# Page gathers ahead of the first columns' load, and the wait for the constants at the first modulation sum

### Which function is being tuned?

```python
shift, scale, gate = jnp.split(silu(c) @ w_ada + b_ada, 3, axis=-1)
h = rms_norm(x, norm_g) * (1 + scale[:, None]) + shift[:, None]
a_q, a_kv, ..., c_silu = split_columns(h @ w_in)
...
a_all = jnp.concatenate([gather_pages(cache_a), P['a_rows']], axis=1)
k_cmp, v_cmp, e_pos, ks_blk, vs_blk = nsa_keyside(a_all, ...)
...
return x + gate[:, None] * (mixed @ w_out)
```

### What was edited?

On GpSimd the 16 gathers are issued before the load of `wf`, and no longer behind the wait for the bias rows and their store. On TensorE the wait for `s_con` moves from ahead of the first tile to the first sum, and to the first sum of squares.

```diff
@@ gpsimd
-            pool.dma_start(wf[:, :], I["w_first"]).then_inc(s_wf, 16)
-
-            pool.wait_ge(b_ev, 5)
-            pool.dma_start(d_rows, btmp[:, :]).then_inc(b_out, 16)
             pool.wait_ge(idx_ok, 1)
             for i in range(NPG):
                 gather(raw[:, i * 512:(i + 1) * 512], I["pool_cmp"], i, s_cmp[i // 4])
+            pool.dma_start(wf[:, :], I["w_first"]).then_inc(s_wf, 16)
+
+            pool.wait_ge(b_ev, 5)
+            pool.dma_start(d_rows, btmp[:, :]).then_inc(b_out, 16)
             pool.wait_ge(b_out, 16)
@@ tensor, ada_sum(i, b)
+                if i == 0:
+                    pe.wait_ge(s_con, 32)
                 pe.wait_ge(ad_ev, i + 1)
@@ tensor, x_squares(k)
                 pe.wait_ge(sq_ok, k + 1)
+                if k == 0:
+                    pe.wait_ge(s_con, 32)
@@ tensor
             pe.wait_ge(cpad_ok, 1)
-            pe.wait_ge(s_con, 32)
```

More of the change, by code:

```diff
@@ L447, in gather @@
                 pool.indirect_dma_start(out=out, out_offset=None, in_=table, in_offset=bass.IndirectOffsetOnAxis(ap=idx[:, i:i + 1], axis=0)).then_inc(s, 16)
+            pool.wait_ge(idx_ok, 1)
+            for i in range(NPG):
+                gather(raw[:, i * 512:(i + 1) * 512], I["pool_cmp"], i, s_cmp[i // 4])
             pool.dma_start(wf[:, :], I["w_first"]).then_inc(s_wf, 16)
@@ L452, in _ @@
             pool.dma_start(d_rows, btmp[:, :]).then_inc(b_out, 16)
-            pool.wait_ge(idx_ok, 1)
-            for i in range(NPG):
-                gather(raw[:, i * 512:(i + 1) * 512], I["pool_cmp"], i, s_cmp[i // 4])
             pool.wait_ge(b_out, 16)
```

### Where does the old version spend its time?

The page is one execution under the profiler, slowest core; times in us unless marked ns, Lnnn a source line. Parts: engine busy times, 40 slices in busy tenths (PEclk is TensorE's granted clock), DMA queues, the critical chain, the costliest instruction groups (busy, mean ns, idle before and its releaser), DMA issues.

```text
span 816.9 us, 7383 instructions; the slowest of 8 cores (776.3 to 816.9 us)
## 1 busy us (share of the span) xinstructions
PE 680.3 (83%) x3112; PEld 411.6 (50%) x3112; DVE 312.8 (38%) x478; ACT 91.2 (11%) x232; POOL 83.1 (10%) x113
## 2 busy tenths in 40 slices
PE   0257767699883999998998799989999677899997
PEld 0023312246673886686787588723333224589332
DVE  0000064040000024999399999920026258400112
ACT  0012120001100012000120110111110014110000
POOL 1000006100800000000007000232000200000000
PEclk9759967699886999999999799999999899775999
DMA  9999996930399411135628321399899935550783
GB/s 279 323 332 323 336 315 179 330 117 1 53 77 293 140 67 56 53 106 194 272 57 295 115 108 54 111 300 336 304 300 306 318 130 181 216 222 7 237 313 115
DMA packets 25680, 160.74 MB, mean 197 GB/s; under 512 B 4309, under 2 KB 4517, under 8 KB 8831
## 3 DMA queue, kind: packets, MB, share of 16 engines
q1 hardware_dynamic: 18864, 135.86, 48.7%
q0 software_dynamic: 5776, 23.21, 11.3%
q10 hardware_dynamic: 1008, 1.20, 0.6%
HBM read 158.93 MB, written 4.17 MB: 200 GB/s over the span
## 4 chain that ended last, share of the span: by engine, by line
PE 62%; DMA 20%; another core or an unknown queue 12%; DVE 3%; ACT 1%; SPq 1%; issue 0%; POOL 0%; DVEq 0%; ACTq 0%
PE bank L746 21%; DMA ring<-in_stream 18%; PE bank L783 12%; PE bank L952 7%; PE bank L624 4%; PE bank L541 3%; PE bank L929 2%; DMA sbias<-bias_rows 1%; PE bank L569 1%; PE bank L551 1%; PE bank L933 1%; PE bank L656 1%; DVE SP L1215 1%; PE bank L940 1%; PE bank L576 1%
## 5 line engine op out<-in xcount | busy, mean ns | idle before, releaser
L746 PE MATMUL bank<-hT,ring 128*128 128x258 f32 x832 | 189.0, 384 | 4.2 <-issue 3.4
L746 PEld LDWEIGHTS bank<-hT,ring 128*128 128x128 f32 x832 | 157.2, 191 | 34.5 <-issue 9.9
L541 PE MATMUL bank<-ring,cpad 128*32 128x512 f32 x384 | 59.5, 713 | 65.7 <-DMA ring<-in_stream 36.8
L783 PE MATMUL bank<-ring,hT 128*68 128x512 f32 (+1 forms) x256 | 111.8, 593 | 2.7 <-DMA ring<-in_stream 2.7
L1350 DVE MAX8 st<-wrk 16x8 f32<-16x2052 f32 x32 | 73.2, 2287 | 1.1
L1351 DVE MATCH_REPLACE8 wrk<-st,wrk 16x2052 f32<-16x2052 f32 x32 | 72.6, 2270 | 0.0
L783 PEld LDWEIGHTS bank<-ring,hT 128*68 128x68 f32 (+1 forms) x256 | 35.5, 142 | 72.1 <-issue 67.3
L624 PE MATMUL bank<-xt,ring 128*128 128x256 f32 x256 | 61.9, 406 | 4.3 <-issue 4.3
L624 PEld LDWEIGHTS bank<-xt,ring 128*128 128x128 f32 x256 | 52.8, 206 | 13.6 <-issue 5.0
L541 PEld LDWEIGHTS bank<-ring,cpad 128*32 128x32 f32 x384 | 10.2, 121 | 89.3 <-DMA ring<-in_stream 45.7
L952 PE MATMUL bank<-ring,siluT 128*68 128x512 f32 x128 | 55.1, 592 | 0.0
(11 more groups left out here) (336 smaller groups left out, 607.7 us busy)
## 6 DMA issues: line engine op xcount, KB each, us to landing
ring<-in_stream SPq DMA_DIRECT2D x125, 1024.0 KB, 6.9
hT<-in_xT SPq DMA_DIRECT2D x4, 1032.0 KB, 35.7
wf<-in_w_first POOLq DMA_DIRECT2D x1, 3808.0 KB, 27.1
bias_repeated<-bias_rows POOLq DMA_DIRECT2D x1, 1728.0 KB, 28.9
bias<-bias_repeated POOLq DMA_DIRECT2D x12, 128.0 KB, 9.0
out_win_old<-in_win_rows POOLq DMA_DIRECT2D x1, 1016.0 KB
xres<-in_x_own POOLq DMA_DIRECT2D x1, 544.0 KB, 6.4
out_y<-yrow SPq DMA_DIRECT2D x4, 136.0 KB
```

The lines of the kernel that those rows point to most:

```text
L541: last = mm(b[r:r + 32, 0:512], cpad[:, 32 * k:32 * k + 32], w[:, x * 512:(x + 1) * 512], start=(q == 0), stop=(q == 3), tile_position=(0, r))
L746: last = mm(bank[b0 + f][:, 0:HALF], w[:, k * P:(k + 1) * P], hT3[:, k, halves[f]], start=(k == 0), stop=(k == KD - 1))
L783: last = mm(bank[2 + c % 2][0:n, 0:512], hT3[:, k, TT - n:TT], w[:, x * 512:(x + 1) * 512], start=(k == 0), stop=(k == KD - 1))
```

### How fast was the old version?

| | |
|---|---|
| time, median of 3 runs | 814.77 us (811.7 to 816.69) |
| time of the profiled execution | 818.68 us |
| its span on core 7, the slowest | 816.9 us |
| spans of cores 0 to 6 | 776.3, 789.3, 790.6, 787.1, 790.9, 814.8, 784.7 us |
| TensorE busy on core 7 | 680.3 us (83%) |
| load of `wf` on core 7: issued, landed after | 4.05 us, 27.1 us |
| gathers into `raw` on core 7: first and last issue, time to landing | 126.7 us, 145.4 us, 11.0 us |
| index for the gathers ready on core 7 (VectorE, line 1219) | 12.0 us |
| tile 27 done by TensorE on core 7 | 136.5 us |

### What did the forecast say?

Transfers were taken to limit the kernel up to the sum after the sixth weight chunk. For core 7, +12.5 (later tiles) - 11.8 (stall gone) - 2 (less contention) gave about -1 us: 814 us predicted, range 802 to 826.

### Faster or slower?

New time over old: 1.0318, so slower.

The changed kernel took 840.07 us (median; 835.8 to 840.1 in the executions that count), the kernel before 813.24 us beside it: ratio 1.0318, 95% interval 1.0221 to 1.0414. It is slower by 3%, outside the predicted range.

A forecast was written before the change was run, and what follows sets the result against it.

The forecast's parts named there:

- The moved wait is worth nothing: First stream tiles: starting TensorE before the constants land gains 0 us, as the fourth tile still lands at 48.8 us.
- The gathers' 4.2 MB delay the saturated stretch by 12.5 us: Early transfer-limited stretch: gathers issued at about 12 us make every stream tile up to the bias rows 12.5 us later.
- mostly idle: From 15 us to the sum after the sixth weight chunk: TensorE mostly idle, DMA engines 0.97 to 1.00 busy.
- TensorE's 11.8 us stall on two cores: At ScalarE's seventh partial copy (150.2 us), cores 5 and 7: stuck behind the gathers, so moving them saves 11.8 us.
- The sum is -1 us for the slowest core: Whole kernel on core 7: +12.5 - 11.8 - 2, about -1 us.
- The 1 to 3 us for the last four tiles: Stretch the gathers leave, 127 to 157 us: less contention for the last four tiles gives 1 to 3 us more.
- The other cores lose about 9 us and end near 800 us, below core 7: Cores with little such stall: they lose about 9 us, end near 800 us and stay below core 7.
- The stages behind 200 us keep their times: Stages behind 200 us: unstated assumption that their durations do not change; no term in the sum.
- a stall that stays: ScalarE's unexplained wait is not the gathers' doing: about 826 us; slower by over 1% had chance 0.24.

### Why was the prediction wrong?

The forecast was 814 us, no change; measured were 840 us, 3.2% slower.

**The moved wait is worth nothing: right.** TensorE stood until 24.3 us for the constants, but the fourth tile behind `hT` decides. With that move alone the kernel ran at 0.9986 (0.9945 to 1.0027) of the time before, and the fourth tile landed at 49.8 us.

**The gathers' 4.2 MB delay the saturated stretch by 12.5 us: right, and the size held.** The bias rows began at 125 us instead of 115 us on the slowest core, and 9 to 15 us later on each core. One reading behind it was off: TensorE was not mostly idle there, but busy 13.6 and 12.7 of 20 us in the two windows from 80 to 120 us of the kernel before; the tiles still set the pace. With the gathers issued under the bias rows instead, they began at 112 to 114 us, and the kernel took 809 us where the changed one took 818 us.

**TensorE's 11.8 us stall on two cores, behind a late ScalarE copy at about 150 us, goes, since it hangs on the gathers: right.** It went when the gathers moved, and came back with 24.1 us of unexplained ScalarE wait on the same two cores when they were issued a second time at the old place. What inside the gathers holds ScalarE up was not tried.

**The sum is -1 us for the slowest core: the step that was partly wrong even at the same clock.** It let a gain at 200 us run through to the end. The 1 to 3 us for the last four tiles were 1.2 us on core 7 (14.5 instead of 15.7 us between its last two copies of partial sums). With the gathers alone moved, core 7 reached the compress matmuls 3 us earlier than with the wait alone moved (201.3 and 204.3 us), but then waited 15.1 instead of 8.1 us for a stream tile that came at about 253 us either way. Where the clock stayed up, the whole change cost 0.5% (818.2 against 816.0 us, 1.0002 to 1.0101); the gathers alone cost 1% where it was lowered in both kernels (848.4 against 841.2 us).

**The other cores lose about 9 us and end near 800 us, below core 7: wrong.** Cores 0 to 4 and 6 lost 2 to 9 us up to the compress matmuls, but cores 0 to 3 ended at 822.6 to 838.2 us and core 7 at 813.4 us. Cores 0, 1 and 3 got a stream tile of the compress matmuls late, at 250 to 254 us, as cores 5 and 7 had before (257 to 258 us); in later runs of the changed kernel it was core 1, or cores 5 and 7. All of cores 0 to 3 ran at the lower clock behind it. What decides which cores get that tile late was not tried.

**The stages behind 200 us keep their times: the unstated step that failed, and the main cause.** The sum took every later duration from the trace before, with its granted clock of 1.00. In the changed kernel six of eight cores were granted 0.81 from about 205 to 370 us. The key and value stage of the slowest core took 255.5 instead of 237.0 us, 18.5 us of the 21.3 us between the two profiled spans; with the full clock the same stage of the changed kernel took 240.8 us, so about 15 us of them go with the clock. In the same execution the two cores that kept the full clock ended at 785.9 and 795.9 us. Run again beside the kernel before, the changed kernel took 837.9 against 814.5 us, again with 0.81 on six cores; on another chip, with the full clock, it took 818.2 against 816.0 us. The strongest way that the forecast had named to a slower time, a stall that stays, was not what happened.

**What brings the lower clock is open, and so is whether the change has a part in it.** Twice the changed kernel had 0.81 for 170 us on six cores and was 3% slower than the kernel before beside it; in the second of these cases the kernel before had a lower mean clock too (0.870 to 0.897), mostly on cores that do not decide its time. At another time on that same chip the kernel before took 841 us with the clock lowered on all cores, and on a second chip neither kernel had it. The chip of the first measurement is not on record, so chip, time and change are not told apart. That it comes because all cores now reach the dense matmuls within 4 us of each other was a theory: it can't be enough alone, since the changed kernel and the one with the gathers under the bias rows had their cores in step with the full clock on that second chip. That it needs the cores in step and something of the chip at that time remains possible. The runs meant to tell (cores in step without the early bytes, and early bytes with two cores set back) were timed when neither kernel, or the kernel before too, had a lowered clock.

The Trainium skill, TensorE: Matmul & The Clock Gate, section "Seeing it yourself", describes a current limiter that takes a die to 13/16 of the clock when three or more of its cores run dense matmuls. The 0.81 here is that figure (13/16 = 0.8125). The traces differ on the rest: of one die cores 6 and 7 had 0.81 while 4 and 5 had 1.00, and where the changed kernel took 818.2 us all eight cores ran dense matmuls at 1.00.

### What carries over to other kernels?

Before issuing a transfer earlier, look at whether the earlier stretch has room: 4.2 MB moved into a stretch with the DMA engines 0.99 busy delayed the stages behind it by their full 9 to 15 us, while with the same gathers under a compute stage the kernel became 0.8% faster than before (0.9862 to 0.997). A stall that is taken away early only counts if the transfer waited for next comes earlier too; here it did not. And when a kernel fills all cores, compare the granted clock of every core in the long stages before explaining a difference by the change's own waits, and time it again in another sitting.

### What was not expected of the hardware?

- The granted clock went by pairs of cores: 0 and 1, 2 and 3, 4 and 5, 6 and 7 had like values of 0.81 or 1.00 in the same windows, and two pairs of one die could differ.
- The level of 0.81 held for some 170 us and then rose to 1.00 at about 371 us on all affected cores of both dies, and at the same time again in the repeat.
- The kernel before took 813.2 us beside the first measurement and 841.2, 816.0, 814.5 and 829.9 us in the four sittings, a spread as large as the effect measured.
- Gathers issued by GpSimd held up ScalarE's next copy by about 12 us on two cores, by about 4 us on two others of that die and not on the other die's.
